# Three float32r terms for the input projections of the second block, and rotary key rows turned once

## The diff under test

The modulated norm is written as two float32r tiles, `hmh` (rounded) and `hml` (the rest). ScalarE rounds each weight tile to float32r and GpSimd subtracts to get the rest; a product is then three float32r products, high by high, high by low and low by high. The gates, latents and gated queries and keys are made in this way. The values of all eight gated heads are made in the latent stage, 512 columns wide, and kept in `la["v"]`. The weights for them, and in the attention stage several scratch tiles, lie in the tile of the output weights, whose load moves from the latent stage to the end of the attention stage's loads. The turned rotary rows of the latent keys are made once, for the first latent pair, and later keys are one multiplication by gain and norm.

```diff
+    def shift(self, act, c):
+        act.wait_ge(self.scaled, c + 3)
+        act.activation(self.high[:, c, :], self.out[:, c, :], ACT.Identity, bias=self.keep["mod"][:, c:c + 1])\
+           .then_inc(self.ready, 1)
...
+    def lows(self, dve):
+        for c in range(KC):
+            dve.wait_ge(self.ready, c + 1)
+            dve.scalar_tensor_tensor(out=self.low[:, c, :], in0=self.out[:, c, :], scalar=self.keep["mod"][:, c:c + 1],
+                                     in1=self.high[:, c, :].bitcast(F32), op0=ALU.add, op1=ALU.subtract)\
+               .then_inc(self.low_done, 1)
...
 def latent_phase
-                    last = pe.matmul(pr[0:rows, m, :], lhs, hm[:, k, :], start=k == 0, stop=k == KC - 1)
+                        for j, (a, r) in enumerate(((high, hmh), (high, hml), (low, hmh))):
+                            last = pe.matmul(to, a[:, k, :], r[:, k, :], start=k == 0 and j == 0, stop=k == KC - 1 and j == 2)
...
+            for i in range(4):
+                tile(i)
+            pe.wait_ge(z_done, 1)
+            for k in range(KC):
+                pe.wait_ge(vl_done, k + 1)
+                for t in range(TT):
+                    tok = slice(t * P, (t + 1) * P)
+                    for j, (x, y) in enumerate(((hmh, vh), (hml, vh), (hmh, vl))):
+                        last = pe.matmul(pr[:, v_banks[t], :], x[:, k, tok], y[:, k % 2, :], start=k == 0 and j == 0,
+                                         stop=k == KC - 1 and j == 2)
+                last.then_inc(v_used, 1)
+            for i in range(4, 7):
+                tile(i)
...
+            def low(i):
+                source, high, to = parts(i)
+                pool.wait_ge(wh_done, i + 1)
+                pool.tensor_tensor(to, source, high.bitcast(F32), ALU.subtract).then_inc(wl_done, 1)
...
 def attention_phase
-        F_SLOTS = [[("raw", 0)], [("raw", 1)], [("ones", 0), ("ones", 1)], [("v", 0)], [("v", 1)], [("v", 2)], [("v", 3)], []]
+        F_SLOTS = [[("raw", 0)], [("raw", 1)], [("ones", 0), ("ones", 1)], [], [], [], [], []]
-                   [("v", 0)], [("rot", 2)], [], [("rot", 1)], [("rot", 3)]]
+                   [("v", 0)], [], [], [("rot", 1)], []]
...
+            sp.wait_ge(qk_done, N // 2 * 4)
+            sp.dma_start(wo[:, :, :], io["w_o_2"].rearrange("(k p) n -> p k n", p=P)).then_inc(wo_in, 16)
...
                     for c in range(KC):
-                        last = pe.matmul(to, wf[:, r, c, :], hm[:, c, :], start=c == 0, stop=c == KC - 1)
+                        for j, (x, y) in enumerate(((wfh, hmh), (wfh, hml), (wfl, hmh))):
+                            last = pe.matmul(to, x[:, r, c, :], y[:, c, :], start=c == 0 and j == 0,
+                                             stop=c == KC - 1 and j == 2)
...
+                    elif kind == "key":
+                        dve.scalar_tensor_tensor(out=qk[0:QK, r, :], in0=raw[0:QK, r, :], scalar=kgain[0:QK, 0:1],
+                                                 in1=rs[0:QK, r - 2, :], op0=ALU.mult, op1=ALU.mult).then_inc(qk_done, 1)
...
-                        if r >= 2:
-                            ch.link(dve.tensor_tensor(qk[0:QK, r, :], qk[0:QK, r, :], rs[0:QK, r - 2, :], ALU.mult))
```

More of the change, by code:

```diff
@@ L248, with __init__ @@
 class NormPair:
-    def __init__(self, keep, ph, h, x, out, total, weighted, sums, rab, ra):
+    def __init__(self, keep, ph, h, x, out, high, low, total, weighted, sums, rab, ra):
         self.keep, self.h, self.x, self.out, self.total, self.weighted = keep, h, x, out, total, weighted
+        self.high, self.low = high, low
         self.sums, self.rab, self.ra = sums, rab, ra
@@ L258, in __init__ @@
         self.gains, self.warm = ph.sb("n_gains", [P, KC]), ph.sb("n_warm", [P, 1])
-        self.summed, self.rooted, self.own, self.scaled, self.ready, self.spread_done = (
-            ph.sem(s) for s in ("n_summed", "n_rooted", "n_own", "n_scaled", "n_ready", "n_spread"))
+        self.summed, self.rooted, self.own, self.scaled, self.ready, self.spread_done, self.low_done = (
+            ph.sem(s) for s in ("n_summed", "n_rooted", "n_own", "n_scaled", "n_ready", "n_spread", "n_low"))
         at = COL["final_norm_w"]
@@ L1602, in latent_phase, with parts @@
         tiles = [("f", 6), ("l", 3), ("l", 4), ("k", 5), ("l", 0), ("l", 1), ("l", 2)]
+        banks = [6, 3, 4, 5, 3, 4, 5]
+        v_banks = [0, 1, 2, 6]
+        def parts(i):
+            kind, m = tiles[i]
+            if kind == "f":
+                return wl[:, :, :], fh[:, :, :], flo[:, :, :]
+            at = KPE_AT - NOPE if kind == "k" else m * P
+            return w[:, :, at:at + P], wh[:, (i - 1) % 2], wlo[:, (i - 1) % 2]
         @blk.sync
@@ L1617, in _, with tile @@
             norm.pe(pe)
[L1618 to L1625, removed]
-                    last = pe.matmul(pr[0:rows, m, :], lhs, hm[:, k, :], start=k == 0, stop=k == KC - 1)
-                last.then_inc(summed, 1)
+            def tile(i):
+                _, high, low = parts(i)
+                to = pr[0:AH if i == 0 else P, banks[i], :]
+                if i >= 4:
+                    pe.wait_ge(evicted, i - 3)
+                if i == 0:
+                    pe.wait_ge(wh_done, 1)
+                    for j, (a, r) in enumerate(((high, hmh), (low, hmh), (high, hml))):
+                        if j == 1:
+                            pe.wait_ge(wl_done, 1)
+                        for k in range(KC):
+                            if j == 0:
+                                pe.wait_ge(norm.ready, k + 1)
+                            elif j == 2:
+                                pe.wait_ge(norm.low_done, k + 1)
+                            last = pe.matmul(to, a[:, k, :], r[:, k, :], start=k == 0 and j == 0, stop=k == KC - 1 and j == 2)
+                else:
+                    pe.wait_ge(wl_done, i + 1)
+                    for k in range(KC):
+                        for j, (a, r) in enumerate(((high, hmh), (high, hml), (low, hmh))):
+                            last = pe.matmul(to, a[:, k, :], r[:, k, :], start=k == 0 and j == 0, stop=k == KC - 1 and j == 2)
+                last.then_inc(summed, 1)
@@ L1629, in _, with high @@
+            for i in range(4, 7):
+                tile(i)
         @blk.scalar
         def _(act):
[L1631 to L1634, removed]
+            def high(i):
+                source, to, _ = parts(i)
+                act.wait_ge(wl_in if i == 0 else w_in[0 if i < 4 else 1], 16)
+                if i >= 3:
+                    act.wait_ge(summed, i - 1)
+                act.activation(to, source, ACT.Copy).then_inc(wh_done, 1)
@@ L1635, in _, with v_high, evict @@
+            def v_high(k):
+                if k == 0:
+                    act.wait_ge(wv_in, 16)
+                if k >= 2:
+                    act.wait_ge(v_used, k - 1)
+                act.activation(vh[:, k % 2, :], wv[:, k, :], ACT.Copy).then_inc(vh_done, 1)
+            def evict(i):
+                kind, m = tiles[i]
                 act.wait_ge(summed, i + 1)
                 if kind == "k":
-                    act.activation(la["kpe"][NOPE:QK, :], pr[NOPE:QK, m, :], ACT.Copy)
-                    act.wait_ge(red_done, 2)
@@ new lines, in evict @@
+                    return
+                act.activation(la["lat"][:, m, :], pr[:, banks[i], :], ACT.Copy)
+                act.activation(oT[:, m, :], pr[:, banks[i], :], ACT.Square).then_inc(evicted, 1)
+            norm.act(act)
+            norm.shift(act, 0)
+            norm.shift(act, 1)
+            high(0)
+            for c in range(2, 5):
+                norm.shift(act, c)
+            high(1)
+            for c in range(5, KC):
+                norm.shift(act, c)
+            high(2)
@@ new lines, in _ @@
+            high(3)
+            evict(1)
+            high(4)
+            v_high(0)
+            evict(2)
+            v_high(1)
+            high(5)
+            evict(3)
+            act.wait_ge(z_done, 2)
+            act.activation(ex[:, :], ex[:, :], ACT.Exp, scale=-1.0).then_inc(ex_done, 1)
+            act.wait_ge(ex_done, 1)
+            act.activation(ex[:, :], ex[:, :], ACT.Ln, bias=1.0).then_inc(ln_done, 1)
+            for k in range(2, KC):
+                v_high(k)
+            act.wait_ge(v_used, KC)
@@ new lines, in _ @@
+            for t in range(TT):
+                act.activation(la["v"][:, t, :], pr[:, v_banks[t], :], ACT.Copy)
+            high(6)
+            act.wait_ge(wf_in, 32)
+            for m in range(2):
+                act.activation(wfh[:, m], wf[:, m], ACT.Copy).then_inc(fox_high, 1)
+            evict(4)
+            act.wait_ge(red_done, 2)
+            act.activation(la["sin"][:, :], ang[:, :], ACT.Sin)
+            act.activation(la["cos"][:, :], red[:, :], ACT.Sin)
+            evict(5)
@@ new lines, in _, with v_low @@
+            evict(6)
+        @blk.gpsimd
+        def _(pool):
+            def low(i):
+                source, high, to = parts(i)
+                pool.wait_ge(wh_done, i + 1)
```

(131 more changed lines are left out.)

67 lines of the change are left out of this document (30 added, 37 removed).

## The program it belongs to

```python
h = _modulate(x, norm1_g, shift1, scale1)          # 512 tokens x 1024
proj = h @ w_in                                    # 1024 x 2216
cq, ckv, kpe, fq, fk, fv, fl = split(proj)         # 384, 256, 32, 512, 512, 512, 8
q_a = (_rms_norm(cq, mla_qa_g) @ w_uq)             # 8 heads x 96
k_nope, v_a = split(_rms_norm(ckv, mla_kva_g) @ w_ukv)
k_a = concatenate([k_nope, broadcast(kpe)])        # 64 + 32 rows, the 32 shared by all heads
q_a, k_a = _rms_norm(q_a, mla_q_g), _rms_norm(k_a, mla_k_g)
# the last 32 rows of q_a and k_a are turned by _rope
o_a = _causal_block_attention(q_a, k_a, v_a)
q_b, k_b = _rms_norm(fq, fox_q_g), _rms_norm(fk, fox_k_g)   # 8 heads x 64
fcum = cumsum(log_sigmoid(fl + b_f))
o_b = _causal_block_attention(q_b, k_b, fv, fcum)
x = x + gate1 * (concatenate([o_a, o_b]) @ w_o)
h2 = _modulate(x, norm2_g, shift2, scale2)
x = x + gate2 * _peer(h2, w_pq, sub_keys, peer_u, peer_v)
```

## Baseline

| what | value |
|---|---|
| median of 3 runs (2837.73 to 2842.66) | 2839.36 us |
| the profiled execution: its own time | 2838.09 us |
| the profiled execution: its span | 2836.3 us |
| TensorE busy, share of the span | 2409.3 us, 85% |
| VectorE busy, share of the span | 2100.3 us, 74% |
| ScalarE busy, share of the span | 996.1 us, 35% |
| GpSimd busy, share of the span | 1160.3 us, 41% |

### Profiler output for the unedited kernel

How to read it: one execution, slowest core, us unless ns; L and a number is a source line. 1 busy time by engine, 2 the same in 40 slices (tenths; PEclk the granted TensorE clock), 3 DMA queues, 4 the chain that set the end, 5 groups by cost and what they waited for, 6 DMA issues and landing times. The chain is left out here.

```text
span 2836.3 us, 36699 instructions
## 1 busy us (share of the span) xinstructions
PE 2409.3 (85%) x12474; PEld 1681.3 (59%) x12474; DVE 2100.3 (74%) x4025; ACT 996.1 (35%) x2031; POOL 1160.3 (41%) x961
## 2 busy tenths in 40 slices
PE   7999989999999999999988888878676666666766
PEld 7999989999999896555565434433222222222222
DVE  7567867888777786455558887777887887778876
ACT  3322256666666622343332322222212221222221
POOL 3453456666666430111104333334443443444442
PEclk9999999999999999999999999999888898888888
DMA  4333732221122165101019999999999999999998
GB/s 120 90 99 113 217 104 60 60 59 52 52 59 60 53 195 169 31 23 31 9 61 395 421 405 421 421 386 421 421 415 401 419 421 421 419 391 421 422 415 336
DMA packets 255983, 672.74 MB, mean 237 GB/s; under 512 B 13653, under 2 KB 184826, under 8 KB 188266
## 3 DMA queue, kind: packets, MB, share of 16 engines
q0 software_dynamic: 73952, 536.91, 45.8%
q1 hardware_dynamic: 181296, 133.93, 15.6%
q10 hardware_dynamic: 602, 0.24, 0.0%
HBM read 668.93 MB, written 2.10 MB: 237 GB/s over the span
## 5 line engine op out<-in xcount | busy, mean ns | idle before, releaser
L2683 PE MATMUL peer_py<-peer_uv,peer_diag 128*128 128x512 f32 x1536 | 835.8, 686 | 332.1 <-ACT peer_diag L2535 331.3
L2191 POOL DMA_INDIRECT peer_uv<-k_peer_uv,peer_idx x512 | 507.7, 992 | 777.3 <-PE peer_py L2683 730.0
L2303 DVE SCALAR_TENSOR_TENSOR peer_spare<-peer_uv,peer_hp 128x1024 bf16<-128x1024 f32 x512 | 622.4, 1217 | 237.2 <-DMA peer_uv<-k_peer_uv,peer_idx 236.5
L2683 PEld LDWEIGHTS peer_py<-peer_uv,peer_diag 128*128 128x128 f32 x1536 | 317.1, 218 | 784.3 <-issue 764.0
L1283 PE MATMUL hgrn_pp<-p_hx,p_whl 128*128 128x264 f32 x3024 | 391.1, 287 | 2.0 <-POOL p_whl L1119 1.9
L1283 PEld LDWEIGHTS hgrn_pp<-p_hx,p_whl 128*128 128x128 f32 x3024 | 374.0, 189 | 5.5 <-issue 4.5
L2527 ACT ACTIVATE peer_ga<-peer_a 128x2 f32<-128x2 f32 x256 | 52.0, 203 | 838.9 <-DVE peer_spare L2303 838.7
L1119 POOL TENSOR_TENSOR p_whl<-p2n_w,p_whl 128x1024 fp32r<-128x1024 f32 x62 | 148.1, 2397 | 191.4 <-ACT p_whl L1173 191.2
L2535 ACT ACTIVATE peer_diag<-keep_ident,peer_wt 128x128 f32<-128x128 f32 x384 | 140.1, 396 | 120.9 <-DVE peer_wt L2312 119.2
L772 PE MATMUL pool_ps<-p_raw,pool_wh 128*128 128x264 f32 x1024 | 168.8, 287 | 5.2 <-DVE pool_sg L986 2.6
L2327 DVE SCALAR_TENSOR_TENSOR peer_running<-peer_uv,peer_wt,peer_running 128x1024 f32<-128x1024 f32 x123 | 158.1, 1285 | 4.5 <-DVE peer_wt L2312 0.2
(11 more groups left out here) (454 smaller groups left out, 4365.9 us busy)
## 6 DMA issues: line engine op xcount, KB each, us to landing
p2n_w<-in_hgrn_w_in SPq DMA_DIRECT2D x62, 512.0 KB, 4.1
pool_w<-in_pool_w_in SPq DMA_DIRECT2D x32, 512.0 KB, 4.2
p_w<-k_pq_heads SPq DMA_DIRECT2D x14, 1024.0 KB, 9.3
pool_out_aw<-in_w_ada SPq DMA_DIRECT2D x16, 768.0 KB, 4.7
hgrn_out_aw<-in_w_ada SPq DMA_DIRECT2D x16, 768.0 KB, 4.8
peer_uv<-k_peer_uv,peer_idx POOLq DMA_INDIRECT x512, 12.6
pool_out_w<-in_pool_w_out SPq DMA_DIRECT2D x7, 1024.0 KB, 7.7
p3a_wf<-in_w_in SPq DMA_DIRECT2D x12, 512.0 KB, 6.5
```

Source lines behind the costliest of these rows:

```text
L2191: pool.indirect_dma_start(out=uv[:, n % DEPTH].rearrange("p w d -> p (w d)"), out_offset=None, in_=io["k_peer_uv"], in_offset=bass.Indirec ...
L2303: dve.scalar_tensor_tensor(out=spare[:, n % 2, :], in0=uv[:, n % DEPTH, 0, :], scalar=1.0, in1=hp[:, t % 2, :], op0=ALU.mult, op1=ALU.mult ...
L2683: last = pe.matmul(py[:, h * 512:(h + 1) * 512], diag[:, products(n) % DIAGS, :], uv[:, n % DEPTH, 1, h * 512:(h + 1) * 512], start=n % (P ...
```

## Measured

New time over old: 1.0053, so slower.

The changed kernel takes 2856.13 us (median of 6 runs, 2851.01 to 2858.66) against 2841.94 us for the kernel before (6 runs beside them). The ratio is 1.0053, with a 95% interval of 1.0042 to 1.0063: about 14 us slower.

The account below looks back on a forecast made before the run. The prediction took TensorE to bound the latent and attention stages: 2839 - 31 (attention) + 17 (latent stage) + 3 (later weight load), about 2828 us, less some microseconds of VectorE key work, gives 2822 us, between 2801 and 2841.

Parts of the forecast that it names:

- TensorE sets the pace ... so work taken from TensorE there should come back as time: Latent stage to attention's end: TensorE, busy 236.9 of 250 us, bounds; removed work returns until the scores-to-probabilities chain takes over.
- 41 us taken off TensorE in attention, three quarters of it counted, 31 us: Attention: three later gated pairs 32 us, turning products about 6, the pair before the loop 3; 31 us counted.
- The turning products: Attention: seven of 16 turning products go, about 6 us off TensorE.
- The quarter taken off for VectorE's reciprocals: Attention: only three quarters of 41 us counted, since VectorE's reciprocals of 3.3 us stall a thinner stream.
- The latent stage 17 us longer: Latent stage: seven tiles give back 8 us, gated values cost 22, first tile waits some 3; net 17 us longer.
- A three-term tile is 1.2 us cheaper than an f32 tile: Tiles of 24 float32r products take about 5.5 us, 1.2 us less than eight f32 products at 6.7 us.
- GpSimd's weight split hides under a tile: Weight splitting: GpSimd's subtraction of about 2.4 us a tile stays hidden under a tile's 5.5 us.
- The later load of the output weights costs 3 us: End of attention: output weights load later, in the last pair's time, counted as 3 us more.
- Some microseconds less for VectorE's work on the keys, 6 us in the sum: Attention keys: the chain sheds VectorE work, taking the forecast from about 2828 to 2822 us.
- The way in which it ends slower: VectorE and ScalarE's chain already holds the loop: some 12 us return, latent stage grows 20; about 2847 us, slower 0.10.

## Review

### Why the prediction was wrong

The forecast was 2822 us, 17 us under the 2839 us known then; the kernel came out about 14 us slower than the kernel before beside it. The main cause is that the change took the gated heads' value products from a place where they cost nothing to one where they cost all their time. In the attention stage most of them ran while TensorE had to wait for VectorE's run of reciprocals and multiplications (12.3 us a gated pair): from a pair's sums of squares to its first gated scores 15.29 us passed with the values and 15.28 without. In the latent stage nothing covers them, and they take 24.5 us. With these products alone put back into the attention stage (in f32, from the rounded norm) the kernel took 2829.19 us, 27 us less than the changed one and 0.995 of the kernel before, with a latent stage 25.0 us shorter and an attention loop 3.2 us shorter. The loop is here the time from the first value product of the attention stage to the last copy of its output; the first gated pair's projection lies ahead of it.

Point by point:

- *"TensorE sets the pace ... so work taken from TensorE there should come back as time"*, from 95% busy between 1190 and 1440 us. This is the step that failed. The share was right and the reading of it was not: in the units that project a gated pair, the value products were what filled the wait for VectorE. Putting 31.9 us of products that nobody reads into those units of the changed kernel, 24.6 us of them in the loop, left the loop at 255.2 us, against 255.9 without them.
- *41 us taken off TensorE in attention, three quarters of it counted, 31 us.* The loop and the stretch ahead of it gave back 6.6 - 1.4 = 5.2 us. Most of the 41 us were value products, 8.2 us for each of three pairs, and their worth was near zero. (The turning products were summed too low: a product leaves two records, and 25 records took 14.6 us in the kernel before, so seven products are 8.2 us and not 6. On TensorE the group went from 19.0 us to 9.0, and 1.0 for the turn of the 32 shared rows.) The quarter taken off for VectorE's reciprocals had the right cause and far too small a size: TensorE's waits in one such pair grew from 1.5 to 6.8 us. With the four reciprocals of each gated pair cut from 1.75 to 0.35 us, the changed kernel gained 17.4 us and the kernel before only 4.8.
- *The latent stage 17 us longer.* It grew by 22.7 us. The six tiles after the first gave back 7.8 us (41.4 to 33.6), as counted with seven at 8. The values took 24.5 us, not 22. The first tile with its norm took 20.3 us in place of 14.0, so its waits cost 6.3 us and not 3: it waits for the low part of the modulated norm, and two of the eight instructions that make it took 2.85 us where the median took 0.74. By these durations that is at most 4.2 of the 6.3 us, an estimate.
- *A three-term tile is 1.2 us cheaper than an f32 tile.* This held, near enough: 5.6 us in place of 6.9, the six later tiles and the loop's query and key tiles alike.
- *GpSimd's weight split hides under a tile.* It held for the tiles: 2.46 us a weight tile, and TensorE was busy 16.8 of the 16.8 us of the three tiles behind the values. During the values it was busy 22.9 of 24.5 us.
- *The later load of the output weights costs 3 us.* No cost is to be seen: from the last output copy to the end the changed kernel took 1378.6 us, the kernel before 1379.3, and the other runs here 1378.9 to 1382.2.
- *Some microseconds less for VectorE's work on the keys, 6 us in the sum.* In the loop VectorE was busy 144.0 us in place of 152.3. What this was worth no run separates from the rest of the loop's gain.
- *The way in which it ends slower.* The forecast named it, a loop held by the chain of VectorE and ScalarE with the latent stage grown by 20 us, and gave 2847 us. That is what happened, and both sizes fell short: 5.2 us came back in place of 12, and the latent stage grew by 22.7. Its chance of 0.10 was too small; the timeline of one gated pair of the kernel before, with a wait of 1.53 us left beside four value groups, shows the hold of VectorE.

The granted clock is a rival that the trace suggests, since it averages 0.90 in the changed kernel's loop and 0.98 before. The product behind TensorE's wait of 3.49 us in a pair's projection took 0.76 us, where the same product behind a wait of 1.53 us took 0.46 us in the kernel before: it ran at the lower of the two levels, 1.2 of 2.4 GHz, after TensorE had waited. The Trainium skill, "TensorE: Matmul & The Clock Gate", Part 1, puts it as "activity releases the throttle". The trace agrees: with the unread products in the waits the clock went to 0.94. The lower clock does not account for the loop as a whole, which took 255.2 us then against 255.9. But it was not free everywhere. Ahead of the loop the clock averaged 0.87, with a wait of 8.96 us in that stretch; with the unread products it was 1.00, and the stretch took 38.3 us in place of 40.7. And behind the wait of 3.49 us TensorE was busy without a gap at about half of the full clock (changed kernel; us, then busy us and records of PE, PEld, DVE, ACT and POOL, the clock granted, DMA share and GB/s):

```profile
1347.89:1352.07 4.18, 4.18 (x16) 3.06 (x16) 2.58 (x10) 1.82 (x5) 0.00 (x0) 0.52 0.00 0
```

From the first gated scores to the next latent pair's products 6.27 us passed (1347.89 to 1354.16), as against 6.29 in the kernel before (1323.80 to 1330.09), which makes a value group of 2.05 us in that time. So slow products took the room that this fourth group had left, about 2 us a pair, an estimate. The unread products fill the same place, so no run shows what this stretch takes at the full clock with the place empty.

### What to carry to other kernels

A high busy share does not make every piece of an engine's work worth its duration. Before moving a piece, read one period of the timeline around it and see what the engine would wait for if the piece were gone. Work that lies under another engine's serial run is free there; moved to a stage that its own engine bounds, it is paid in full. Here the three-term products and the single turning of the keys, together and with the values left in the attention stage, were worth 13.7 us against the kernel before (2829.19 against 2842.92); what each of the two is worth was not tried.

### What was not expected of the hardware

An instruction of VectorE stretched to nearly four times its length beside GpSimd. The tile view of after gives the durations (min/median/max, ns) of the instructions that make the low part of the modulated norm:

```profile
L319 DVE SCALAR_TENSOR_TENSOR p_hml<-p_wo,keep_mod,p_hmh x8: 737/741/2852, 1106.2 to 1115.1; 128x512 fp32r<-128x512 f32 x8
```

Two of the eight take about 2.85 us in the 9.6 us in which GpSimd subtracts two weight tiles (2.38 us each, starting at 1106.15 and 1108.93 us). The Trainium skill, "GPSIMD Engine Reference", section "Specifications", says that GpSimd shares its SBUF interfaces with VectorE and contends with VectorE instructions that have two SBUF inputs; this instruction has two, and the trace agrees, with 2.85 against 0.74 us. That is agreement in time, not a test: what a latent stage without GpSimd beside these instructions would take was not tried. (The eight average 1.265 us, 10.1 us in all, which is six of 0.74 and two of 2.85.)
